# One ring slot less in every stage, and the default scratch area for dynamic DMA

### Which function is being tuned?

```python
def first_block(x, ...):
    h = x
    for i in range(DEPTH):                      # DEPTH = 2
        hn = rms_norm(h, norm_mix[i])
        h = h + (forgetting_attention(hn, ...) if i % 2 == 0 else retention(hn, ...))
        hn = rms_norm(h, norm_ffn[i])
        h = h + hier_moe(hn, ...)               # top 2 of 32 experts, w_gu 1024x1024, w_down 512x1024 each
    return rms_norm(h, norm_final)

def second_block(x, c, ctx, c_ctx, ...):
    for l in range(DEPTH):
        mod, modc = c_act @ w_mod[l] + b_mod[l], cc_act @ w_mod[l] + b_mod[l]
        ...                                     # mLSTM, gated unit and convolution on px and pc, then w_out
        x = x + g1 * (y_x @ w_out[l])
        x = x + g2 * swiglu(rmsnorm(x, norm2_g[l]) * (1.0 + sc2) + sh2, w_gu[l], w_down[l])
        ...                                     # the same for the context stream, except in the last layer

def reference(x, ...):
    return second_block(first_block(x, ...), ...)
```

### Which lines change?

Every stage but the last norm has one ring slot less: attention 6 to 5, both expert stages 6 to 5, retention 5 to 4, both mixers and both feed-forward blocks 8 to 7. The number of slots that an expert stage hands on to the next stage (`room.keeps = NMOE - 1`) falls from 5 to 4 with it. The scratch area for dynamic DMA descriptors, set to 8192 bytes before, takes the default size.

```diff
-NMOE = 6
+NMOE = 5
@@ fox
-            room = Room("fox", 6, None, [])
+            room = Room("fox", 5, None, [])
@@ ret
-            room = Room("ret", 5, before, opened)
+            room = Room("ret", 4, before, opened)
@@ x_mixer
-            room = Room(f"mix{L}", 8, before, opened)
+            room = Room(f"mix{L}", 7, before, opened)
@@ x_ffn
-            room = Room(f"ffn{L}", 8, before, opened)
+            room = Room(f"ffn{L}", 7, before, opened)
@@ kernel
-    nc = _bacc.Bacc("TRN2", target_bir_lowering=False, num_devices=1, dynamic_dma_scratch_size=8192)
+    nc = _bacc.Bacc("TRN2", target_bir_lowering=False, num_devices=1)
```

### Where does the old version spend its time?

How to read it: one execution, slowest core, us unless ns; L and a number is a source line. 1 busy time by engine, 2 the same in 40 slices (tenths; PEclk the granted TensorE clock), 3 DMA queues, 4 the chain that set the end, 5 groups by cost and what they waited for, 6 DMA issues and landing times. The chain is left out here.

```text
span 2444.4 us, 45087 instructions
## 1 busy us (share of the span) xinstructions
PE 2204.5 (90%) x19490; PEld 1782.0 (73%) x19490; DVE 1122.8 (46%) x1982; ACT 886.9 (36%) x1491; POOL 51.1 (2%) x94
## 2 busy tenths in 40 slices
PE   7998798998796999879999998978888998898999
PEld 7967466765464996867777775636678998777999
DVE  5355335433523634453333333524765555746554
ACT  4444242133212443332222222324344444444443
POOL 0000000000000000000000000000000000000001
PEclk9999899998998999989999999988889999988999
DMA  7494899999999558659999999897314545413551
GB/s 282 155 342 167 351 426 405 395 410 421 423 421 360 182 184 311 240 214 394 398 412 407 401 410 422 337 425 255 122 44 145 175 159 177 138 35 121 182 172 44
DMA packets 138928, 676.27 MB, mean 277 GB/s; under 512 B 10592, under 2 KB 10848, under 8 KB 76512
## 3 DMA queue, kind: packets, MB, share of 16 engines
q1 hardware_dynamic: 130048, 614.77, 65.4%
q0 software_dynamic: 8672, 58.50, 6.0%
HBM read 672.17 MB, written 1.05 MB: 275 GB/s over the span
## 5 line engine op out<-in xcount | busy, mean ns | idle before, releaser
L463 PE MATMUL bank<-xx,high 128*128 128x256 f32 (+1 forms) x3296 | 630.0, 292 | 35.0 <-DVE xx L624 22.5
L463 PEld LDWEIGHTS bank<-xx,high 128*128 128x128 f32 (+1 forms) x3296 | 520.6, 193 | 90.3 <-issue 60.9
L463 PE MATMUL bank<-xx,low 128*128 128x256 f32 (+1 forms) x1648 | 473.0, 287 | 0.0
L463 PEld LDWEIGHTS bank<-xx,low 128*128 128x128 f32 (+1 forms) x1648 | 319.2, 194 | 1.5
L412 DVE TENSOR_TENSOR low<-lane,high 128x1024 fp32r<-128x1024 f32 (+1 forms) x112 | 130.7, 1170 | 307.1 <-ACT high L401 307.0
L401 ACT ACTIVATE high<-lane 128x1024 fp32r<-128x1024 f32 (+1 forms) x112 | 113.1, 1014 | 291.9 <-PE bank L463 291.9
L463 PE MATMUL bank<-hx,high 128*128 128x256 f32 x1056 | 197.1, 288 | 0.0
L463 PEld LDWEIGHTS bank<-hx,high 128*128 128x128 f32 x1056 | 164.1, 191 | 16.1 <-issue 15.2
L463 PE MATMUL bank<-hx,low 128*128 128x256 f32 x528 | 149.0, 282 | 0.0
L1438 ACT ACTIVATE hs<-bank 64x256 f32<-64x256 f32 x64 | 24.1, 377 | 269.4 <-PE bank L1425 269.3
L463 PE MATMUL bank<-gth,high 128*128 128x256 f32 x384 | 111.6, 291 | 6.9 <-DVE gtl L622 5.2
(11 more groups left out here) (575 smaller groups left out, 4083.2 us busy)
## 6 DMA issues: line engine op xcount, KB each, us to landing
ring__16<-in_expert_gu_blocks SPq DMA_DIRECT2D x63, 1024.0 KB, 10.2
ring__50<-in_expert_gu_blocks SPq DMA_DIRECT2D x32, 1024.0 KB, 13.5
ring__14<-in_expert_gu_blocks SPq DMA_DIRECT2D x32, 1024.0 KB, 10.0
ring__15<-in_expert_gu_blocks SPq DMA_DIRECT2D x32, 1024.0 KB, 11.7
ring__14<-in_expert_down_blocks SPq DMA_DIRECT2D x32, 1024.0 KB, 7.7
ring__15<-in_expert_down_blocks SPq DMA_DIRECT2D x32, 1024.0 KB, 8.7
ring__149<-in_expert_gu_blocks SPq DMA_DIRECT2D x32, 1024.0 KB, 9.9
ring__150<-in_expert_gu_blocks SPq DMA_DIRECT2D x32, 1024.0 KB, 10.6
```

Source lines behind the costliest of these rows:

```text
L463: done = pe.matmul(out, a.bitcast(F32R), b.bitcast(F32R), start=it["start"] and k == 0 and q == 0 and not halves, stop=stop)
```

### How long did it take before?

| | |
|---|---|
| time, median of 3 runs | 2446.2 us (2443.69 to 2453.26) |
| the profiled execution: its time, its span | 2446.2 us, 2444.4 us |
| busy share of the span: PE, PEld, DVE, ACT, POOL | 90%, 73%, 46%, 36%, 2% |
| mean granted TensorE clock | 0.940 |
| read from HBM, mean rate over the span | 672.17 MB, 275 GB/s |
| queue of SyncE (q1): MB, share of 16 engines | 614.77 MB, 65.4% |
| queue of GpSimd (q0): MB, share of 16 engines | 58.50 MB, 6.0% |

### Did it help?

New time over old: 1.0095, so slower.

| | before | after |
|---|---|---|
| time, median | 2446.15 us (2443.69 to 2453.26) | 2471.35 us (2466.17 to 2473.38) |
| ratio to before, 95% interval | | 1.0095 (1.0076 to 1.0115) |
| span of the profiled execution | 2444.4 us | 2470.8 us |

The change makes the kernel 0.95% slower, about 25 us. The page after begins like this; the work is the same, 19,490 matmuls and 676.27 MB, and the mean rate from HBM falls from 275 to 272 GB/s.

The account below looks back on a forecast made before the run. Transfers were taken to set the pace in the first expert stage, level with TensorE in the second. Losses of 12, 5, 3 and 2 us summed to +22 us, giving 2468 us, 8 times in 10 between 2447 and 2500.

Parts of the forecast that it names:

- the pause that the prediction named: First expert stage, 14.8 us without an issue after 399.96 us: dry with six slots, 2.5 us more idle with five.
- The pauses that begin to show: First expert stage: with five slots, gaps of 10 to 12 us between issues begin to leave the transfers idle.
- The rival of a loss in the few long pauses alone: Four remaining queued transfers outlast nearly all gaps; about 2450 us, not slower; chance of within 0.5% given as 0.26.
- The 12 us: First expert stage: five or six blocks lose 2 to 2.5 us each, estimated from SyncE's waits for down-quarter slots.
- The second expert stage: Loss of 5 us from one slot less, since its frees are evenly spaced and TensorE is the busy engine.
- Retention, cut to four slots: Retention, where 940 to 960 us already runs at 399 GB/s and share 1.05: a loss of 3 us.
- One MB less fetched ahead: Start of each expert stage: less weight data loaded in advance, a loss of 2 us in all.
- The scratch area: Larger area for GpSimd's descriptors: no gain found, as GpSimd's waits are for buffers.

Follow-up runs that it names:

- another five-slot kernel, with the default size: The changed kernel with the first expert stage's four turns of side work spread within each block: 2456.63 us, ratio to before 1.0034.

### Why was the prediction right on the time, and where a step of it failed?

The prediction was 2468 us, slower, in a range of 2447 to 2500; the changed kernel took 2471.35 us, against 2446.15 us before.

**The main cause.** The loss is the sixth ring slot of the two expert stages. With the scratch size at 8192 bytes and all other rings at their lower numbers, the kernel took 2464.61 us with five slots in the expert stages, ratio to before 1.0072 (1.0047 to 1.0098), and 2444.71 us with six, ratio 0.9987 (0.9967 to 1.0007). So 19.9 us of the loss belong to these slots, with the number that the stages hand on, which moves with them; the 6.7 us between that five-slot kernel and the changed one are taken up below, with the scratch area. In the traces of before and after the first expert stage grew by 16.3 us and the second by 7.5, of 26.4 us in all.

**How a lost slot costs time.** In the first expert stage the transfers set the pace: where nothing holds them up they run at 423 to 427 GB/s, and a microsecond in which they stand still is lost. The Trainium skill, HBM Reference, section Specifications (TRN2), gives about 425 GB/s for a core that streams alone, bounded by its 16 DMA engines; the traces agree, with 425 GB/s over 360 us. They stand still when all slots are full and TensorE is busy with something else. With five slots SyncE issued nothing for 15.2 us, and in 4 us of that pause the engines were at 0.18 while TensorE worked 4.00 of 4 us. The other model's side work among the experts is what makes TensorE late. With it moved behind the first 30 blocks, six and five slots came to within 3.2 us of each other from the first to the 28th scatter, against 15.2 us in the kernel's own order; from the stage's start they were 6.5 us apart, against 14.6. Over 360 us of that they moved 425 and 423 GB/s. So most of the first stage's loss needs the side work among the experts, and five slots by themselves transfer as fast as six. Of the 6.5 us, one pause of SyncE's queue behind VectorE's work on the experts' places holds about half; the 3.3 us before the first scatter have no cause that is shown.

**The step that failed: which pauses cost time, and how much.** The prediction took the pauses of SyncE's queue one by one. A pause of 14.8 us near 400 us, at which the transfers ran dry with six slots already, was to leave 2.5 us more idle with five; pauses of 10 to 12 us were to begin to show; five or six blocks at 2 to 2.5 us each made 12 us. The stage lost 16.3 us, and not at the pause that the prediction named. Up to the tenth expert, a stretch that holds this pause and the next long one, five slots were 0.8 us behind six; 15.5 of the 16.3 us came after it (with 8192 bytes of scratch in both kernels, 3.5 us before it and 14.3 us after). The pauses that begin to show are the part that held: further on six slots covered a pause of 12.5 us (413 GB/s over 20 us), and five did not cover the pause of 12.9 us at the same place (346 GB/s). So in these traces the lost slot cost where six slots just sufficed, more than where they ran dry too. Stretches of 20 us under 400 GB/s went from three to eight, while the pauses of over 10 us stayed seven and the longest hardly grew (14.9 and 15.2 us). The rival of a loss in the few long pauses alone, about 2450 us, fails on the same numbers. The 12 us were drawn from the sum of SyncE's waits for the slots of the down quarters, and that sum didn't grow: 253.3 us before, 247.9 after.

Nor does the length of single pauses settle the price. With the side work spread within each block, the pauses from the first scatter on were at most 10.7 us, and five slots still cost the stage 13.9 us over six. In that kernel two pauses of 10.7 and 7.9 us followed on each other with one load between, and the engines were at 0.15 in the second. That the slots carry TensorE's lag summed over several holds fits this; it is argued, and no run isolates it.

**The second expert stage** was put at 5 us, since TensorE is the busy engine there and frees slots evenly. Where that holds, the lost slot cost nothing: from the first scatter to the end of the 20th expert's, every trace took 369.3 us to 0.1 us, with six slots or five. The 7.5 us come behind it, where TensorE is no longer always busy: the remainder of 165.0 us became 172.6, and 388 GB/s became 368. So the reason given was sound for the part that lost nothing, and it left out the part that lost. No run changed that stretch alone, so that the same lag is at work there is argued and not shown.

**Retention, attention and the loads fetched ahead.** Retention, cut to four slots where the DMA share is 1.05, was put at 3 us; the stretch up to the second router took 1.3 us more. Attention had no term, and the way to the first expert stage took 1.5 us more, but across the traces it took 229.7 to 231.2 us with six slots in attention and 229.9 to 231.2 us with five, so no cost is shown. With six slots in the expert stages and the lower numbers in both, the kernel lost nothing that can be measured, so together they cost at most a microsecond or two. One MB less fetched ahead was put at 2 us for the two stages. In the first the way to the first scatter was 0.6 us shorter with five slots, so that term isn't shown either. The terms that were too high made up for part of the two that were too low, 12 us for 16.3 and 5 us for 7.5; that the sum came within 4 us of the measured time is in part luck.

**The scratch area** was said to buy nothing. With 8192 bytes put back and five slots kept, the kernel took 2464.61 us, ratio 1.0072 (1.0047 to 1.0098), an interval that overlaps that of the changed kernel (1.0076 to 1.0115), and the expert stages kept their loss. The part behind the expert stages was 5.5 us shorter in its trace, which goes with TensorE's mean granted clock there (0.93 against 0.92); another five-slot kernel, with the default size, was as short. So no cost of the default size is shown, and one of a few microseconds isn't excluded. The Trainium skill, SBUF — State Buffer, section on the SBUF size, puts the scratch for DMA descriptors at 16 KiB per partition. If that is the default and is counted as the 8192 bytes are, it takes 8 KiB more than before, an estimate from that page, which is one ring slot. No run here shows that size.

### What carries over to other kernels?

Where transfers set the pace, look at the pauses that the ring only just covers: a lost slot exposed one of 12.5 us here, while the stretch with the pause of 14.8 us, which ran the ring dry already, lost under 1 us more. So the longest pause doesn't give the price. Count the windows in which the DMA share drops while the consumer is fully busy, and compare their number and depth between the two kernels. The same cut cost nothing where the consumer was the limit (369.3 us for 20 experts of the second stage, with six slots or five), so memory for slots belongs in the stages that stream. Before a change to a setting takes the blame or the credit, compare the stages that it doesn't touch: here the part behind the expert stages differed by up to 7 us between traces, together with the granted clock.

### What was not expected of the hardware?

The part behind the expert stages, the same 5,116 matmuls in every kernel, took 771.7 to 773.4 us in two of the profiled executions and 776.1 to 779.1 us in the other six. In the shorter ones TensorE's busy time was 701.3 to 701.4 us at a mean granted clock of 0.93, in after 709.57 us at 0.92. It didn't go with the scratch size: each size had both. Both short ones had five slots in the expert stages, but so had two of the long ones, and eight executions are too few to say more. The difference is as large as the second expert stage's whole loss.
